# Prompt attention of a decoder step: far scores between the two heads' transposes, exponents after the copies, first bias strip loaded a stage earlier

## The chip, the cores and the metric

The kernel runs on one core of a Trainium2 chip. The metric is the device time of one execution in microseconds (us). The median of three runs is given, and one further execution was profiled. TensorE is called PE in the rows (PEld: its weight loads), VectorE DVE, ScalarE ACT, GpSimd POOL; SP is SyncE, which issues most DMAs here, and SPq, PEq or DVEq is an engine's sequencer.

## What is computed

One layer of a decoder for a prompt of 1024 tokens and a sample group of 8 × 4 tokens. The part that matters here is sparse attention over the prompt: 8 query heads of width 64 on 2 key/value heads, queries in blocks of 128. Each head has three branches, each with a softmax of its own and a relative-position bias, mixed by gates:

```python
o_cmp, o_sel = _cmp_sel_attend(qb, q_pos, kc, vc, ks_blk, vs_blk, rel_bias)  # compressed, selected keys
logits = jnp.einsum('nqghd,nsgd->nghqs', qg, k) * HEAD_DIM ** -0.5 + bias     # window of 512
p = _masked_softmax(logits, mask)
o_win = jnp.einsum('nghqs,nsgd->nqghd', p, v)
return g[..., 0:1] * o_cmp + g[..., 1:2] * o_sel + g[..., 2:3] * o_win
```

With at most 16 blocks of 64 keys in a prompt of 1024, the selected branch takes all keys up to the query: these are the "far" scores below. The window and the compressed keys give the "near" scores.

## The kernel before

`prompt_attention` does 32 steps, one for each (j, i): j is a pair of heads (one for each key/value head, g = 0 and 1), i a block of 128 queries. i rises from 0 to 7 for j = 0, falls for j = 1, rises for j = 2 and falls for j = 3. A step has i + 1 blocks of far keys, up to 5 window blocks and one block of 63 compressed keys, so 3 to 14 blocks.

Each engine has its own hand-written list, and semaphores join them.

- TensorE: `far_scores` (L901) of both heads into PSUM banks 0 to 3, `near_scores` (L913, L917) into the same banks when VectorE has read the far ones, `turn` (L928): transposes of the weighted probabilities of one head, in groups of up to four blocks, through three PSUM banks used in turn, and `multiply` (L941): probabilities times values, both heads. A group of `turn` waits until ScalarE has copied the group three before it.
- VectorE: `far` and `close` (L961) add the bias to the scores, write them to SBUF and keep the minimum; `weigh` (L985, L988) divides by the sums and multiplies by the gates. `far` of step n waits for the transposes of step n − 2, whose buffer it writes.
- ScalarE: `exp` (L1018), three instructions a head, `copy` (L1027, L1030) of the transposed groups to SBUF, and `out` (L1037), the copy of a finished output.
- SyncE: a strip of biases for each j is four transfers from the DRAM tensor bias_rows (L879, L880), two buffers in turn; then the reload of x in three pieces (L885).

The orders, with m the step of the scores and n − 1, n − 2 the steps behind it, are for TensorE: second head's `turn` of m − 2, `near_scores` of m, `multiply` of m − 2, `far_scores` of m + 1, first head's `turn` of m − 1; and for ScalarE: second head's `copy` of m − 2, `exp` of m for the first head, `out` of m − 2, first head's `copy` of m − 1, `exp` of m for the second head.

Ahead of this stage stands `sample_attention`, in a block of its own with a barrier behind it. There SyncE only gathers pages (L295) into the buffer x and another one; the first half's pages lie in x and are last read by the output product L726 of that half, which counts up the semaphore `pv`.

Of the kernel before, what the change touches and what calls it, by code (L numbers as in the profile page):

```python
# [24 lines left out]
P = 128  # L25
# [26 lines left out]
VECS, VECW = 2048, 768  # L52
STRS, STRW = 1920, 640
# [9 lines left out]
O_CP = O_TMP + 2 * D  # L63
# [569 lines left out]
def sample_attention(nc, K, I):  # L633
# [3 lines left out]
    S = K.sem  # L637
    ar = K.big[:, O_HT:BIG]
# [22 lines left out]
    with nc.Block() as block:  # L661
        @block.sync
        def _(sp):
            gather(sp, K, 1, "sel")

        @block.gpsimd
        def _(pool):
# [164 lines left out]

def prompt_attention(nc, K, I):


    S = K.sem
    ar = K.big[:, O_HT:BIG]
    near = [[ar[:, 2560 * g:2560 * g + STRS] for g in range(2)],  # L840
            [ar[:, 5120 + STRS * g:5120 + STRS * (g + 1)] for g in range(2)]]
    inside = [[ar[:, 2560 * g + STRS:2560 * (g + 1)] for g in range(2)],
              [K.top[:, O_CP + 192 + STRW * g:O_CP + 192 + STRW * (g + 1)] for g in range(2)]]
    sc = [[ar[:, 8960 + 1728 * (2 * b + g):8960 + 1728 * (2 * b + g + 1)] for g in range(2)] for b in range(2)]
    pt = [x.rearrange("p (b n) -> p b n", b=14) for x in (K.top[:, O_TMP:O_TMP + 1792], ar[:, 15872:17664])]
    sta = [[ar[:, 17664 + 16 * (2 * b + g):17664 + 16 * (2 * b + g + 1)] for g in range(2)] for b in range(2)]
    strip_came = [S(f"pa_strip{b}") for b in range(2)]
    far_done, far_taken, near_done, near_taken = S("pa_far"), S("pa_far_taken"), S("pa_near"), S("pa_near_taken")
    minima, exps, probs = S("pa_minima"), S("pa_exp"), S("pa_probs")
    factors = S("pa_factors")  # L850
# [22 lines left out]
    with nc.Block() as block:  # L873
        @block.sync
        def _(sp):
            def strip(j):
                for g in range(2):
                    base = (j + 4 * g) * (VECS + VECW)
                    sp.dma_start(near[j % 2][g], bass.AP(K.vec_dram.tensor, base, [[1, P], [1, STRS]])).then_inc(strip_came[j % 2], 16)  # L879
                    sp.dma_start(inside[j % 2][g], bass.AP(K.vec_dram.tensor, base + VECS, [[1, P], [1, STRW]])).then_inc(strip_came[j % 2], 16)  # L880

            strip(0)
            strip(1)
            for a, b in PIECES:
                sp.dma_start(K.XT[:, :, a:b], I["xt"][:, :, a:b]).then_inc(K.x_came, 16)  # L885
            for j in range(2, 4):
                sp.wait_ge(near_taken, 8 * (j - 1))
                strip(j)

        @block.tensor  # L890
        def _(pe):
            def far_scores(n):
                j, i = STEPS[n]
                if n:
                    pe.wait_ge(near_taken, n)
                w = (i + 1) * P
                for x in range(0, w, 512):
                    y = min(x + 512, w)
                    for g in range(2):
                        r = slice(64 * g, 64 * g + 64)  # L900
                        last = nc.tensor.matmul(K.ps[:, 1024 * g + x:1024 * g + y], K.FM[r, j, i * P:(i + 1) * P], K.FM[r, 6, x:y],  # L901
                                                start=True, stop=True)
                last.then_inc(far_done, 1)

            def near_scores(n):
                j, i = STEPS[n]
                pe.wait_ge(far_taken, n + 1)
                lo, w = max(0, i - 4) * P, min(i + 1, 5) * P
                for x in range(0, w, 512):
                    y = min(x + 512, w)  # L910
                    for g in range(2):
                        r = slice(64 * g, 64 * g + 64)
                        nc.tensor.matmul(K.ps[:, 1024 * g + x:1024 * g + y], K.FM[r, j, i * P:(i + 1) * P], K.FM[r, 7, lo + x:lo + y],  # L913
                                         start=True, stop=True)
                for g in range(2):
                    r = slice(64 * g, 64 * g + 64)
                    last = nc.tensor.matmul(K.ps[:, 1024 * g + 640:1024 * g + 640 + NCMP], K.FM[r, j, i * P:(i + 1) * P], K.KCP[r, :],  # L917
                                            start=True, stop=True)
                last.then_inc(near_done, 1)

            def turn(n, g):
                pe.wait_ge(probs, 2 * n + g + 1)
                for k, (_, bl) in enumerate(groups(n)):
                    t = turns[n, g, k]
                    if t >= 3:
                        pe.wait_ge(copied, t - 2)
                    for x, (col, w, _, _) in enumerate(bl):
                        last = nc.tensor.transpose(K.bank[4 + t % 3][:w, x * P:(x + 1) * P], sc[n % 2][g][:, col:col + w], K.ident[:, :])  # L928
                    last.then_inc(turned, 1)

            def multiply(n):
                if n >= 4:
                    pe.wait_ge(o_taken, n - 3)
                gs = groups(n)
                for k, (first, bl) in enumerate(gs):
                    pe.wait_ge(copied, turns[n, 1, k] + 1)
                    for x, (_, w, kind, t) in enumerate(bl):
                        for g in range(2):
                            r = slice(64 * g, 64 * g + 64)
                            v = K.VCP[:NCMP, r] if kind == 2 else K.VT[:, t, kind * KV + 64 * g:kind * KV + 64 * g + 64]  # L940
                            last = nc.tensor.matmul(K.bank[7][r, (n % 4) * P:(n % 4 + 1) * P], v, pt[g][:w, first + x, :],  # L941
                                                    start=first + x == 0, stop=k == len(gs) - 1 and x == len(bl) - 1)
                last.then_inc(pv, 1)

            far_scores(0)
            for m in range(N + 2):
                if m >= 2:
                    turn(m - 2, 1)
                if m < N:
                    near_scores(m)  # L950
                if m >= 2:
                    multiply(m - 2)
                if m + 1 < N:
                    far_scores(m + 1)
                if 1 <= m <= N:
                    turn(m - 1, 0)

        @block.vector
        def _(dve):
# [4 lines left out]
            def far(n, g):  # L964
                j, i = STEPS[n]
                if n >= 2:
                    dve.wait_ge(turned, turns[n - 2, g, len(groups(n - 2)) - 1] + 1)
                w = (i + 1) * P
                return add(sc[n % 2][g][:, 0:w], K.ps[:, 1024 * g:1024 * g + w], near[j % 2][g][:, 895 + w:895:-1], sta[n % 2][g][:, 1:2])

            def close(n, g):
                j, i = STEPS[n]
                s, m, strip = sc[n % 2][g], sta[n % 2][g], near[j % 2][g]
                w = min(i + 1, 5) * P
                top = 992 + P * i
                add(s[:, 1024:1024 + w], K.ps[:, 1024 * g:1024 * g + w], inside[j % 2][g][:, w - 1::-1], m[:, 2:3])
                return add(s[:, 1664:1664 + NCMP], K.ps[:, 1024 * g + 640:1024 * g + 640 + NCMP],
                           strip[:, top:top - 16 * NCMP + 15:-16] if i else strip[:, top::-16], m[:, 0:1])

# [12 lines left out]
            for n in range(N):  # L992
                j, i = STEPS[n]
                if n % 8 == 0:
                    dve.wait_ge(strip_came[j % 2], 64 * (j // 2 + 1))
                dve.wait_ge(far_done, n + 1)
                far(n, 0)
                far(n, 1).then_inc(far_taken, 1)
                if n:
                    weigh(n - 1, 0)  # L1000
                dve.wait_ge(near_done, n + 1)
                close(n, 0).then_inc(minima, 1)
                close(n, 1).then_inc(minima, 1)
                dve.wait_ge(minima, 2 * n + 2)
                dve.sem_inc(near_taken, 1)
                if n:
                    weigh(n - 1, 1)
# [4 lines left out]
        def _(act):  # L1012
# [26 lines left out]
            for m in range(N + 2):  # L1039
                if m >= 2:  # L1040
                    copy(m - 2, 1)
                if m < N:
                    exp(m, 0)
                if m >= 2:
                    out(m - 2)
                if 1 <= m <= N:
                    copy(m - 1, 0)
                if m < N:
                    exp(m, 1)

# [816 lines left out]
def program(nc, I, O):  # L1867
    ctx = ExitStack()
    with ctx:
# [54 lines left out]
        K.cmp_w1_came = [K.sem(f"cmp_w{v}_came") for v in range(2)]  # L1924
        K.sample_came = K.sem("sample_operands")
        K.sample_o = K.big[:, BIG - 256:BIG].rearrange("p (h n) -> p h n", h=2)
        K.pools = {"cmp": I["pool_cmp"], "sel": I["pool_sel"]}
        K.windows = [(K.V[:, 0:4, :], K.V[:, 4:8, :]),
                     tuple(K.big[:, O_HT + 8192 + 2048 * i:O_HT + 10240 + 2048 * i].rearrange("p (n t) -> p n t", n=4) for i in range(2))]
# [218 lines left out]
```

## Time and profile before

| | us |
|---|---|
| median of 3 runs (2200.03 to 2201.2) | 2200.91 |
| the profiled execution | 2200.3 |
| its span, first to last instruction | 2198.5 |
| stage of prompt attention, in the span | about 472 to 792 |

The timeline rows have the start in the span, the time taken, engine, source line, operation, output and inputs with their shapes, and in brackets how long the engine was idle before and who ended that. A row of the timeline can stand for several instructions in a line. Matmul rows overlap, since TensorE pipelines them.

### The profile page before, as it was taken

How to read it: one execution, taken by the hardware profiler on the slowest of the kernel's cores; microseconds unless marked ns; L12 is line 12 of the kernel's file. 1: busy time of each engine (PE TensorE's matmuls, PEld its weight loads, DVE VectorE, ACT ScalarE, POOL GpSimd, SP SyncE). 2: the span in 40 equal slices, each digit the busy share in tenths (PEclk: the TensorE clock that was granted, in tenths of full speed). 3: DMA queues.
4: the chain of work that ended last, by engine and by line, in shares of the span. 5: the costliest groups of instructions: out<-in, count | busy, mean ns of one | idle time of the engine just before them, and what ended most of it. 6: DMA issues, size and time to landing. Idle time of an engine off the chain costs nothing. (4 is left out here: it accounts for less than half of the span.)

```text
span 2198.5 us, 26010 instructions
## 1 busy us (share of the span) xinstructions
PE 1960.7 (89%) x10820; PEld 1546.8 (70%) x10820; DVE 785.3 (36%) x1667; ACT 533.8 (24%) x1182; POOL 251.1 (11%) x108
## 2 busy tenths in 40 slices
PE   7989989558788869989988899499999999999994
PEld 4555548436665646665667366499999999999994
DVE  3001123236576543520023113234434344343446
ACT  2112220016576542001122001221112211112113
POOL 0000000000000000000000001333223332233322
PEclk9999999768899879999999999699999999999997
DMA  5521017642010030041121600111011110111102
GB/s 204 145 80 50 0 40 179 184 145 64 18 49 1 1 134 1 0 153 39 38 115 46 242 1 0 43 58 51 27 39 58 58 51 27 39 58 58 49 14 79
DMA packets 95896, 145.09 MB, mean 66 GB/s; under 512 B 40541, under 2 KB 72349, under 8 KB 93885
## 3 DMA queue, kind: packets, MB, share of 16 engines
q1 hardware_dynamic: 91694, 140.30, 18.7%
q10 hardware_dynamic: 4088, 3.17, 0.5%
q8 instruction: 85, 1.39, 0.3%
q14 instruction: 29, 0.24, 0.0%
HBM read 132.37 MB, written 14.19 MB: 67 GB/s over the span
## 5 line engine op out<-in xcount | busy, mean ns | idle before, releaser
L1691 PE MATMUL ps<-ff_in_high,ff_weights_high 128*128 128x352 f32 x1056 | 341.8, 324 | 18.7 <-POOL ff_weights_low L1650 18.7
L1691 PE MATMUL ps<-ff_in_low,ff_weights_high 128*128 128x352 f32 x1056 | 339.5, 321 | 0.0
L1691 PE MATMUL ps<-ff_in_high,ff_weights_low 128*128 128x352 f32 x1056 | 339.1, 321 | 0.0
L1691 PEld LDWEIGHTS ps<-ff_in_high,ff_weights_high 128*128 128x128 f32 x1056 | 199.0, 188 | 19.7 <-POOL ff_weights_low L1650 19.7
L1691 PEld LDWEIGHTS ps<-ff_in_low,ff_weights_high 128*128 128x128 f32 x1056 | 199.2, 189 | 0.0
L1691 PEld LDWEIGHTS ps<-ff_in_high,ff_weights_low 128*128 128x128 f32 x1056 | 198.7, 188 | 0.0
L1819 DVE TENSOR_TENSOR x<-ps,x 128x352 f32<-128x352 f32 x264 | 138.2, 525 | 154.8 <-PE ps L1708 154.7
L373 PE MATMUL ps<-big 128*128 128x512 f32 (+3 forms) x432 | 160.8, 534 | 6.2 <-DVE top L406 6.2
L1708 PE MATMUL ps<-ff_act_high,ff_down_high 128*128 128x352 f32 x480 | 154.9, 323 | 0.1
L1708 PE MATMUL ps<-ff_act_high,ff_down_low 128*128 128x352 f32 x480 | 153.8, 320 | 0.0
L1708 PE MATMUL ps<-ff_act_low,ff_down_high 128*128 128x352 f32 x480 | 153.8, 320 | 0.0
L373 PEld LDWEIGHTS ps<-big 128*128 128x128 f32 (+1 forms) x432 | 78.8, 183 | 87.2 <-issue 79.9
L1018 ACT ACTIVATE big<-big 128x63 f32<-128x63 f32 (+8 forms) x192 | 114.4, 601 | 78.0 <-DVE big L961 77.7
L1650 POOL TENSOR_TENSOR ff_weights_low<-ff_weights,ff_weights_high 128x1024 fp32r<-128x1024 f32 x44 | 105.4, 2396 | 236.7 <-ACT ff_weights_high L1730 236.7
L1227 PE MATMUL ps<-big 128*128 128x352 f32 x384 | 122.0, 478 | 7.5 <-DVE big L1161 5.5
L1796 DVE TENSOR_SCALAR ff_conv<-ff_row,ff_small 128x1024 f32<-128x1024 f32 x22 | 38.9, 1768 | 250.5 <-ACT ff_row L1747 250.5
L961 DVE CUSTOM_DVE_ANT_0 big<-ps,big 128x63 f32<-128x63 f32 (+8 forms) x160 | 81.7, 536 | 109.5 <-PE ps L928 92.4
L1300 PE MATMUL ps<-big 128*128 128x352 f32 x384 | 115.6, 463 | 1.3 <-PEq L1497 1.3
L265 PE MATMUL ps<-big,top 128*128 128x352 f32 x384 | 115.1, 460 | 0.2 <-DMA top<-in_w_fm 0.2
L1273 PE MATMUL ps<-big,top 128*128 128x352 f32 x384 | 113.8, 459 | 0.0
L1227 PEld LDWEIGHTS ps<-big 128*128 128x128 f32 x384 | 75.4, 198 | 50.6 <-issue 8.1
L1300 PEld LDWEIGHTS ps<-big 128*128 128x128 f32 x384 | 73.7, 192 | 42.6 <-issue 2.7
(274 smaller groups left out, 2878.1 us busy)
## 6 DMA issues: line engine op xcount, KB each, us to landing
ff_weights<-in_w_up SPq DMA_DIRECT2D x22, 512.0 KB, 4.1
ff_weights<-in_w_gate SPq DMA_DIRECT2D x22, 512.0 KB, 4.2
ff_down<-in_w_down SPq DMA_DIRECT2D x22, 512.0 KB, 3.5
x<-in_xt SPq DMA_DIRECT2D x6, 1408.0 KB, 14.3
big<-bias_rows SPq DMA_DIRECT2D x8, 960.0 KB, 7.5
top<-in_mem_kt SPq DMA_DIRECT2D x7, 1024.0 KB, 11.0
big<-in_w_tm SPq DMA_DIRECT2D x8, 652.0 KB, 16.3
top<-in_mem_v SPq DMA_DIRECT2D x5, 1024.0 KB, 17.3
```

The costliest lines, as they stand in the source:

```text
L265: last = nc.tensor.matmul(K.bank[3 * (c % 2) + p][:, 0:b - a], ring[:, c % 2, k, :], K.HT[:, k, a:b], start=k == 0, stop=k == KD - 1)
L373: last = nc.tensor.matmul(K.bank[3 * (t % 2) + s][:r, 0:b - a], K.HT[:, k, t * P:t * P + r], w[:, k, a:b], start=k == 0, stop=k == KD - 1)
L961: return nc.vector.tensor_tensor_reduce(out=out, in0=scores, in1=bias, scale=1.0, scalar=3e38, op0=ALU.add, op1=ALU.min, accum_out=least)
L1018: nc.scalar.activation(s[:, x:y], s[:, x:y], ACT.Exp, bias=m[:, b:b + 1], scale=-1.0, accum_out=m[:, 8 + b:9 + b]).then_inc(exps, 1)
L1227: last = nc.tensor.matmul(K.bank[n % 4][:, 0:b - a], w[:, c, k, :], K.HT[:, k, a:b], start=k == 0, stop=k == KD - 1)
L1273: last = nc.tensor.matmul(K.bank[QB[c % 2][p]][:, 0:b - a], xq_ring[:, c % 2, k, :], K.HT[:, k, a:b], start=k == 0, stop=k == KD - 1)
L1300: last = nc.tensor.matmul(K.bank[n % 4][:, 0:b - a], w[:, c, k, :], K.HT[:, k, a:b], start=k == 0, stop=k == KD - 1)
L1650: nc.gpsimd.tensor_tensor(w_low[:, s], landing[:, s], w_high[:, s], ALU.subtract).then_inc(low_done[s], 1)
L1691: last = nc.tensor.matmul(K.bank[3 * s + x][:, 0:b - a], w[:, s, ws], h[:, k, a:b], start=k + n == 0, stop=k == KD - 1 and n == 2)
L1708: last = nc.tensor.matmul(K.bank[6 + n % 2][:, 0:b - a], w[:, at], x[:, c % SLOTS, a:b], start=e + m == 0, stop=e == 1 and m == 2)
L1796: nc.vector.tensor_scalar(ct[:, 0:SEQ], ext[:, 0:SEQ], w[0], w[3], ALU.mult, ALU.add)
L1819: nc.vector.tensor_tensor(K.XT[:, o, a:b], K.bank[6 + n % 2][:, 0:b - a], K.XT[:, o, a:b], ALU.add).then_inc(down_taken, 1)
```

## The change

Four transfers of the first bias strip move into the block of sample attention, behind a wait for `pv`, to a place in x; the other strips get two other buffers, and the reload of x waits until the first eight steps have read theirs. On TensorE the second head's transposes move up by most of a round, to directly behind the far scores, and the first head's ahead of them. On ScalarE the first head's copies move ahead of the first head's exponents.

```diff
@@ sample_attention, SyncE
             gather(sp, K, 1, "sel")
+            sp.wait_ge(pv, 1)
+            bias_strips(sp, K, 0, *K.first_strips)
@@
+def bias_strips(sp, K, j, near, inside, came):
+
+    for g in range(2):
+        base = (j + 4 * g) * (VECS + VECW)
+        sp.dma_start(near[g], bass.AP(K.vec_dram.tensor, base, [[1, P], [1, STRS]])).then_inc(came, 16)
+        sp.dma_start(inside[g], bass.AP(K.vec_dram.tensor, base + VECS, [[1, P], [1, STRW]])).then_inc(came, 16)
@@ prompt_attention
+    first = K.first_strips
+    second = ([ar[:, STRS * g:STRS * (g + 1)] for g in range(2)],
+              [ar[:, 2 * STRS + STRW * g:2 * STRS + STRW * (g + 1)] for g in range(2)], S("pa_strip1"))
+    third = ([ar[:, 5120 + STRS * g:5120 + STRS * (g + 1)] for g in range(2)],
+             [K.top[:, O_CP + 192 + STRW * g:O_CP + 192 + STRW * (g + 1)] for g in range(2)], S("pa_strip2"))
+    strips = (first, second, third, second)
@@ SyncE
-            strip(0)
-            strip(1)
+            for j in range(1, 3):
+                bias_strips(sp, K, j, *strips[j])
+            sp.wait_ge(near_taken, 8)
             for a, b in PIECES:
                 sp.dma_start(K.XT[:, :, a:b], I["xt"][:, :, a:b]).then_inc(K.x_came, 16)
-            for j in range(2, 4):
-                sp.wait_ge(near_taken, 8 * (j - 1))
-                strip(j)
+            sp.wait_ge(near_taken, 16)
+            bias_strips(sp, K, 3, *strips[3])
@@ TensorE
             far_scores(0)
             for m in range(N + 2):
-                if m >= 2:
-                    turn(m - 2, 1)
                 if m < N:
                     near_scores(m)
                 if m >= 2:
                     multiply(m - 2)
+                if 1 <= m <= N:
+                    turn(m - 1, 0)
                 if m + 1 < N:
                     far_scores(m + 1)
                 if 1 <= m <= N:
-                    turn(m - 1, 0)
+                    turn(m - 1, 1)
@@ ScalarE
             for m in range(N + 2):
                 if m >= 2:
                     copy(m - 2, 1)
+                if 1 <= m <= N:
+                    copy(m - 1, 0)
                 if m < N:
                     exp(m, 0)
                 if m >= 2:
                     out(m - 2)
-                if 1 <= m <= N:
-                    copy(m - 1, 0)
                 if m < N:
                     exp(m, 1)
@@ places
+        K.first_strips = ([x[:, STRS * g:STRS * (g + 1)] for g in range(2)],
+                          [x[:, 2 * STRS + STRW * g:2 * STRS + STRW * (g + 1)] for g in range(2)], K.sem("pa_strip0"))
```

ScalarE, the step with i = 6 of j = 1 (m = 9), before. "big" is the place of the scores (and of the second head's transposed copies), "top" that of the first head's copies and of the outputs, "ps" is PSUM.

```order
L1027 COPY big<-ps 128x512 x3
L1027 COPY big<-ps 128x128
L1030 COPY big<-ps 63x128
L1018 ACTIVATE big<-big 128x896
L1018 ACTIVATE big<-big 128x640
L1018 ACTIVATE big<-big 128x63
L1037 ACTIVATE top<-ps 128x128
L1027 COPY top<-ps 128x512 x3
```

The same place of the changed kernel:

```order
L1032 COPY big<-ps 128x512 x3
L1032 COPY big<-ps 128x128
L1035 COPY big<-ps 63x128
L1032 COPY top<-ps 128x512 x3
L1032 COPY top<-ps 128x128
L1035 COPY top<-ps 63x128
L1023 ACTIVATE big<-big 128x896
L1023 ACTIVATE big<-big 128x640
```

The first head's copies stand ahead of its exponents now; the output copy (L1042 in the changed kernel) and the second head's exponents follow behind.

TensorE between the multiplies of two steps, i = 6 to i = 5 of j = 1, before:

```order
L901 MATMUL ps<-top 128x512 x2
L901 MATMUL ps<-top 128x256 x2
L928 MATMUL ps<-ident,big 128x128 x13
L928 MATMUL ps<-ident,big 63x128
L928 MATMUL ps<-ident,big 128x128 x13
L928 MATMUL ps<-ident,big 63x128
L913 MATMUL ps<-top 128x512 x2
```

And in the changed kernel:

```order
L933 MATMUL ps<-ident,big 128x128 x13
L933 MATMUL ps<-ident,big 63x128
L906 MATMUL ps<-top 128x512 x2
L906 MATMUL ps<-top 128x256 x2
L933 MATMUL ps<-ident,big 128x128 x13
L933 MATMUL ps<-ident,big 63x128
L918 MATMUL ps<-top 128x512 x2
```

The far scores (L901, now L906) have moved from ahead of both heads' transposes to between them.

## Rows read from the trace of the kernel before

**Rows 1.** The page, its head.

```profile
span 2198.5 us, 26010 instructions
```

**Rows 2.** Waits, 472 to 792 us: engine, line, releaser; total us, times, longest.

```profile
DVE big L961 <- PE ps L928: 92.4, 52, 4.4
...
DVE big L961 <- DMA big<-bias_rows: 10.0, 1, 10.0
...
ACT top L1027 <- PE ps L928: 39.4, 32, 2.1
...
PE ps L928 <- ACT big L1027: 14.3, 8, 2.0
PE ps L901 <- DVEq L1005: 3.7, 6, 1.3
```

**Rows 3.** Timeline, the start of the stage.

```profile
472.39 0.36 SPq L879 DMA_DIRECT2D big<-bias_rows  x1
...
472.45 0.49 PE L901 MATMUL ps<-top 64*128 64x128 f32 x4 [0.86 <-PEq L661]
...
482.13 0.29 DVE L961 CUSTOM_DVE_ANT_0 big<-ps,big 128x128 f32<-128x128 f32 x1 [10.00 <-DMA big<-bias_rows]
```

**Rows 4.** Timeline of TensorE and ScalarE, the end of the step m = 9.

```profile
573.85 1.56 PE L901 MATMUL ps<-top 64*128 64x512 f32 x8
575.34 3.41 PE L928 MATMUL ps<-ident,big 128*128 128x128 f32 x26
580.60 0.44 PE L928 MATMUL ps<-ident,big 128*128 128x128 f32 x2 [1.84 <-ACT big L1027]
...
571.27 1.04 ACT L1018 ACTIVATE big<-big 128x896 f32<-128x896 f32 x1 [4.24 <-DVE big L961]
...
576.04 1.74 ACT L1027 COPY top<-ps 128x512 f32<-128x512 f32 x4 [1.79 <-PE ps L928]
...
577.79 1.05 ACT L1018 ACTIVATE big<-big 128x896 f32<-128x896 f32 x1
...
579.97 1.70 ACT L1027 COPY big<-ps 128x512 f32<-128x512 f32 x4
```

**Rows 5.** Timeline of VectorE, second far reading of steps 9 and 10.

```profile
566.27 1.09 DVE L961 CUSTOM_DVE_ANT_0 big<-ps,big 128x896 f32<-128x896 f32 x1 [2.81 <-PE ps L928]
...
581.08 0.96 DVE L961 CUSTOM_DVE_ANT_0 big<-ps,big 128x768 f32<-128x768 f32 x1 [2.84 <-PE ps L928]
```

**Rows 6.** Timeline of sample attention: last page gather, output product of the first half.

```profile
408.35 30.20 SPq L295 DMA_DIRECT2D big<-in_pool_sel  x32
...
447.23 2.00 PE L726 MATMUL ps<-top,big 32*32 32x128 f32 x56
```

**Rows 7.** Groups by line, 472 to 792 us: busy us in all, mean ns of one.

```profile
L1018 ACT ACTIVATE big<-big 128x63 f32<-128x63 f32 (+8 forms) x192 | 114.4, 601 | 78.0 <-DVE big L961 77.7
...
L1037 ACT ACTIVATE top<-ps 128x128 f32<-128x128 f32 x32 | 8.6, 268 | 13.1 <-PE ps L941 13.0
```

**Rows 8.** Timeline of TensorE, far scores of i = 6 and i = 0 (j = 1).

```profile
558.73 1.77 PE L901 MATMUL ps<-top 64*128 64x512 f32 x8
...
627.50 0.49 PE L901 MATMUL ps<-top 64*128 64x128 f32 x4
```

**Rows 9.** Windows: length, busy us (instructions) by engine, granted clock, DMA share, GB/s.

```profile
472.00:475.00 3.00, 0.49 (x4) 0.33 (x4) 0.13 (x1) 0.00 (x0) 0.00 (x0) 1.00 0.54 161
482.00:506.00 24.00, 18.66 (x86) 11.48 (x88) 13.68 (x65) 11.03 (x46) 0.00 (x0) 0.50 0.76 278
554.00:557.00 3.00, 3.00 (x30) 3.00 (x30) 2.82 (x11) 1.84 (x3) 0.00 (x0) 0.50 0.00 0
543.00:627.00 84.00, 69.27 (x642) 52.95 (x636) 45.29 (x142) 52.76 (x153) 0.00 (x0) 0.90 0.10 32
```

More of the change, by code:

```diff
@@ L839, in prompt_attention @@
     ar = K.big[:, O_HT:BIG]
[L840 to L843, printed above, removed]
+    first = K.first_strips
[4 more added lines that the diff above has]
+    strips = (first, second, third, second)
     sc = [[ar[:, 8960 + 1728 * (2 * b + g):8960 + 1728 * (2 * b + g + 1)] for g in range(2)] for b in range(2)]
@@ L846, in prompt_attention @@
     sta = [[ar[:, 17664 + 16 * (2 * b + g):17664 + 16 * (2 * b + g + 1)] for g in range(2)] for b in range(2)]
-    strip_came = [S(f"pa_strip{b}") for b in range(2)]
     far_done, far_taken, near_done, near_taken = S("pa_far"), S("pa_far_taken"), S("pa_near"), S("pa_near_taken")
@@ L875, in _ @@
         def _(sp):
[L876 to L880, printed above, removed]
-            strip(0)
-            strip(1)
+            for j in range(1, 3):
+                bias_strips(sp, K, j, *strips[j])
+            sp.wait_ge(near_taken, 8)
             for a, b in PIECES:
                 sp.dma_start(K.XT[:, :, a:b], I["xt"][:, :, a:b]).then_inc(K.x_came, 16)
-            for j in range(2, 4):
-                sp.wait_ge(near_taken, 8 * (j - 1))
-                strip(j)
+            sp.wait_ge(near_taken, 16)
+            bias_strips(sp, K, 3, *strips[3])
         @block.tensor
@@ L968, in far @@
                 w = (i + 1) * P
-                return add(sc[n % 2][g][:, 0:w], K.ps[:, 1024 * g:1024 * g + w], near[j % 2][g][:, 895 + w:895:-1], sta[n % 2][g][:, 1:2])
+                return add(sc[n % 2][g][:, 0:w], K.ps[:, 1024 * g:1024 * g + w], strips[j][0][g][:, 895 + w:895:-1], sta[n % 2][g][:, 1:2])
             def close(n, g):
                 j, i = STEPS[n]
-                s, m, strip = sc[n % 2][g], sta[n % 2][g], near[j % 2][g]
+                s, m, strip = sc[n % 2][g], sta[n % 2][g], strips[j][0][g]
                 w = min(i + 1, 5) * P
                 top = 992 + P * i
-                add(s[:, 1024:1024 + w], K.ps[:, 1024 * g:1024 * g + w], inside[j % 2][g][:, w - 1::-1], m[:, 2:3])
+                add(s[:, 1024:1024 + w], K.ps[:, 1024 * g:1024 * g + w], strips[j][1][g][:, w - 1::-1], m[:, 2:3])
                 return add(s[:, 1664:1664 + NCMP], K.ps[:, 1024 * g + 640:1024 * g + 640 + NCMP],
@@ L994, in _ @@
                 if n % 8 == 0:
-                    dve.wait_ge(strip_came[j % 2], 64 * (j // 2 + 1))
+                    dve.wait_ge(strips[j][2], 128 if j == 3 else 64)
                 dve.wait_ge(far_done, n + 1)
```

## The prediction

> **What bounds the kernel now.** I went from the page to the list of waits between 472 and 792 us, the stage of prompt attention, then to the timeline of that stage, and last to the windows with the granted clock. The whole span is 2198.5 us [rows 1]; nothing outside the stage and the end of sample attention is touched, so the sum is made on those 320 us. A measurement of this kernel can tell a change of about 0.2% (4.4 us) from none.
>
> The waits show three engines that pass one step round in a circle, none of them full [rows 2]. VectorE waits 92.4 us for transposes (L928), ScalarE 39.4 us for transposes to copy, TensorE 14.3 us in eight waits for ScalarE's copies of the second head. One wait stands apart: 10.0 us for a DMA of bias_rows. It is the start of the stage: SyncE issues the first strip at 472.39, the first far scores are out at 472.45 + 0.49 = 472.94, and VectorE starts at 482.13 [rows 3].
>
> Then I followed one step with i falling from 7 to 6, from VectorE's second far reading at 566.27 to the next at 581.08: 14.81 us [rows 5]. Read the end of it in [rows 4, 5]. TensorE has finished the multiplies at 573.85 and starts far scores, 1.49 us until its transposes at 575.34. ScalarE starts to copy at 576.04, 0.70 later; copies until 577.79 (1.75); then the exponents of the second head, until 579.97 (2.18); then the first copy of the second head. This frees the PSUM bank on which the last group of transposes waits: it starts 0.63 after 579.97, at 580.60, and VectorE reads 0.48 later. From 573.85 that is 1.49 + 0.70 + 1.75 + 2.18 + 0.63 + 0.48 = 7.23 us, and every part is on the path. The exponents of the first head (from 571.27, the same shapes) are **not** on it: they run under the multiplies. This is the point at which the change bites.
>
> **The change part by part.**
>
> *First strips.* After the change SyncE waits for the first half's output product of sample attention and then issues the four transfers of the first strip. That product is done by 447.23 + 2.00 = 449.23, and SyncE's page gather ended at 408.35 + 30.20 = 438.55, so nothing else is queued behind the new wait [rows 6]. Before, the first strip needed 482.13 − 472.39 = 9.74 us to be there, with the second strip behind it in the queue; from 449.23 it lands near 459, some 13 us before it is read. VectorE can then start at 472.94 and a hand-over: 482.13 − 472.94 = 9.19, I take **−9.1 us**. The reload of x now waits for eight steps, and is not read before the stage is over; the second and third strips go out at the stage's start and have eight steps before use; the last waits for step 16 and has eight steps as well. All of this costs nothing under that cover; without it one strip costs at most the 9.7 us just read.
>
> *Order of TensorE and ScalarE with i falling.* The far scores move behind the first head's transposes, out of the chain above: they save 1.49 in the step read. But ScalarE now copies the first head **before** it takes the first head's exponents. Those exponents and the output copy (L1037) thereby stand between the copies and the second head's exponents, and enter the chain. The same step becomes 0.70 + 1.75 + 2.18 + 0.27 + 2.18 + 0.63 + 0.48 = 8.19: +0.96 us. Meanwhile TensorE has the far scores and three groups of transposes to do, about 3 us; it waits for the bank all the same.
>
> For all falling steps: exponents take 114.4 us for 64 heads [rows 7], each of the eight sizes eight times, so one run of eight steps holds 114.4 / 8 = 14.3 us of one head's exponents, and 8 × 0.268 = 2.1 of output copies: 16.4 enter. The far scores that leave are those of the next step, 1.77 at i = 6 falling evenly to 0.49 at i = 0 [rows 8], 7 × (1.77 + 0.49) / 2 = 7.9, and 0.49 for the rising run's first: 8.4. The run j = 1 loses 16.4 − 8.4 = 8.0; j = 3 has no far scores after it and loses 8.5. Sum **+16.5 us**. Bounds: if only the eight steps in which TensorE waited for a copy [rows 2] pay, 8 × 0.96 = 7.7; above, 16.5 and the clock below.
>
> *The same with i rising.* In the first three steps of j = 2 the waits are as in the end of j = 1, and the exchange costs the mean of that run, 1.0 each, less where the chain passes over VectorE: I take **+2**, bounds 0 and 3. In the other rising steps the first head's transposes move forward into TensorE's wait for VectorE's near readings. That wait is 3.7 us, in six waits [rows 2]: I take all of it, **−3.7**, bounds 0 and twice that, because the slow first steps of j = 0 hold more.
>
> *Clock.* The granted clock of TensorE is 0.50 (1.2 GHz) from 554 to 557, after the waits of the falling step, and 0.90 as a mean from 543 to 627 [rows 9]: a fifth of 84 us at the lower level, 16.8 us that do 8.4 us of work at the upper. The wait for the bank grows by about 1 us on 3 (1.84 in [rows 4] and the wait for VectorE behind it), and so may this share: a third of 8.4 is 2.8 in one run, 5.6 in two; several steps are at 1.2 GHz already, so I take half, **+3**. Bounds −9 and +8. The lower one is the start of the stage: the clock is 1.00 from 472 to 475 and 0.50 from 482 to 506, behind the wait for the strip. Without that wait it may stay up, and half of TensorE's 18.66 us there, 9, is at stake; I take nothing of it, since in the smallest steps TensorE still waits for VectorE in each. The upper one is such a share grown by half in both runs. The Trainium skill ("TensorE: Matmul & The Clock Gate", section on HAM oscillation) speaks against this change here: where each round of a loop has a wait that is long enough, the clock falls anew in every round. By that rule every falling step would run slow, and the sum would be that of rival C, 2223.4, in place of 2209.6. The trace agrees in part: the clock does fall after such a wait, but four fifths of the stretch are at the upper level.
>
> The sum: −9.1 + 16.5 + 2 − 3.7 + 3 = +8.7 us. The profiled execution took 2200.3, 0.6 below the median of the runs, 2200.91. On that median: **2209.6 us**, 0.4% slower.
>
> **The rivals.**
>
> *A, faster.* The far scores between the two heads' transposes give ScalarE the time to free the banks, and TensorE's 14.3 us of waits for copies vanish, with the strip and the 3.7: 2200.9 − 9.1 − 14.3 − 3.7 = 2173.8. For it: a bank is then wanted 1.5 us later. Against it: between the copies of the two heads stand 2.18 + 0.27 + 2.18 = 4.6 us of ScalarE, and TensorE fills only 3 of them. It decides from the point where two heads' exponents are shorter than far scores and three groups; at i = 6 they are not, and with smaller i the far scores shrink faster. Chance 0.11.
>
> *B, no change.* The exchange costs only where TensorE was seen to wait for a copy: −9.1 + 7.7 − 3.7 + 3 = −2.1, 2198.8. For it: VectorE's waits are more than ScalarE's, so some steps may not run over ScalarE. Against it: ScalarE waited for transposes before the copies in 32 places, one in each step [rows 2]. Chance 0.12.
>
> *C, much slower.* Each longer wait brings the clock down for longer: the lower level's share doubles in both falling runs: 2 × 8.4 = 16.8 in place of 3, 2223.4. For it: 0.50 comes after each long wait seen. Against: the waits grow by a third only. Chance 0.08.
>
> *D, the strip brings nothing*, because the stage's start is held by something that the DMA wait hides, or the strip comes late after all: 2218.7. Against it: far scores are there at 472.94. Chance 0.05.
>
> **How the numbers follow.** My forecast has 0.64, with 2204 to 2215 as its own range (the bounds of the terms taken one at a time). The range 2198 to 2220 adds B and D, 0.81 in all. Faster is A, 0.11; no change is B, 0.12; the forecast, C and D are slower, 0.77.
>
> **What would show it.** VectorE's first reading comes near 473 and the wait for bias_rows is gone. In a falling step ScalarE waits for transposes with the first head's exponents still ahead of it; TensorE's wait for the copy of the second head grows from 1.84 to about 3 us; the step from i = 7 to 6 grows from 14.8 to 15.5 to 16. Wrong it is if falling steps get shorter than 14 us, if TensorE's waits for copies go, or if the first reading stays behind 480.

## The result, and the profile after

The changed kernel takes 2214.64 us (median of 4 runs, 2213.46 to 2216.64) against 2200.8 for the kernel before (4 runs, 2200.03 to 2201.2): ratio 1.0064, 95% interval 1.0047 to 1.0082. It is 13.8 us slower. Its profiled execution took 2214.99. In it the source lines of this stage have numbers five higher than before (far scores L906, near scores L918 and L922, transposes L933, multiplies L946, bias additions L966, exponents L1023, copies L1032 and L1035, output copy L1042).

The head of its page, which answers to [rows 1]:

```profile
span 2213.2 us, 26011 instructions
```

The start of the stage in its timeline (start, us, engine, line, operation, idle before), which answers to [rows 3]:

```profile
450.50 0.36 SPq L841 DMA_DIRECT2D x<-bias_rows  x1
...
473.56 0.49 PE L906 MATMUL ps<-top 64*128 64x128 f32 x4 [0.86 <-PEq L661]
...
474.22 0.29 DVE L966 CUSTOM_DVE_ANT_0 big<-ps,x 128x128 f32<-128x128 f32 x1 [0.97 <-PE ps L906]
```

The first strip is issued at 450.50, and VectorE reads 0.66 us after the far scores began, not 9.68 as in [rows 3]. That part of the change did what it says. (The far scores themselves begin 1.11 later than before; this lag stands already in sample attention, which the change does not touch but for SyncE's queue.)

The waits of the stage, 472 to 806 us (engine, line, releaser; total us, times, longest), against [rows 2]:

```profile
ACT top L1032 <- PE ps L933: 130.1, 32, 8.7
DVE big L966 <- PE ps L906: 75.9, 32, 4.1
...
DVE big L966 <- PE ps L933: 36.6, 25, 3.8
PE ps L918 <- DVE big L966: 28.2, 32, 1.3
...
PE ps L933 <- ACT big L1032: 22.3, 8, 2.9
ACT big L1023 <- DVE big L966: 17.4, 1, 17.4
...
PE ps L946 <- ACT big L1032: 15.8, 14, 2.8
```

A second wait of TensorE for ScalarE, ahead of the multiplies, was small in the kernel before:

```profile
PE ps L941 <- ACT big L1027: 3.4, 4, 1.5
```

The wait for bias_rows is gone. ScalarE's wait for transposes has grown from 39.4 to 130.1, because it now waits there with the first head's exponents still undone, and its wait for scores ahead of the exponents has shrunk from 77.7 [rows 7] to 17.4, a single wait at the start. TensorE's eight waits for the second head's copies have grown from 14.3 to 22.3, half as long again. Its waits for the same copies ahead of the multiplies (L946) have grown more, from 3.4 in four to 15.8 in 14: the prediction has no such wait. VectorE's wait for transposes, 92.4 before, is now shared between far scores (75.9) and transposes (36.6): 112.5.

The falling step that the prediction read, from VectorE's second far reading of step 9 to that of step 10 [rows 4, 5], now looks like this. TensorE:

```profile
567.01 1.77 PE L933 MATMUL ps<-ident,big 128*128 128x128 f32 x14
568.71 1.56 PE L906 MATMUL ps<-top 64*128 64x512 f32 x8
570.20 1.53 PE L933 MATMUL ps<-ident,big 128*128 128x128 f32 x12
574.59 0.44 PE L933 MATMUL ps<-ident,big 128*128 128x128 f32 x2 [2.86 <-ACT big L1032]
```

ScalarE:

```profile
567.70 1.73 ACT L1032 COPY top<-ps 128x512 f32<-128x512 f32 x4 [8.59 <-PE ps L933]
...
569.45 1.05 ACT L1023 ACTIVATE big<-big 128x896 f32<-128x896 f32 x1
...
571.63 0.27 ACT L1042 ACTIVATE top<-ps 128x128 f32<-128x128 f32 x1
571.79 1.05 ACT L1023 ACTIVATE big<-big 128x896 f32<-128x896 f32 x1
...
573.95 1.70 ACT L1032 COPY big<-ps 128x512 f32<-128x512 f32 x4
```

VectorE, the second far readings of steps 9 and 10:

```profile
558.36 1.09 DVE L966 CUSTOM_DVE_ANT_0 big<-ps,big 128x896 f32<-128x896 f32 x1 [3.65 <-PE ps L933]
...
575.06 0.96 DVE L966 CUSTOM_DVE_ANT_0 big<-ps,big 128x768 f32<-128x768 f32 x1 [3.78 <-PE ps L933]
```

The step has grown from 14.81 to 16.70. From the start of the first head's transposes (567.01): 0.69 to the copy, 1.75 of copies, 2.18 of the first head's exponents, 0.16 of output copy, 2.16 of the second head's exponents, 0.64 to the released group, 0.47 to VectorE: 8.05. The prediction worked out 8.19 for this chain, and 7.23 for the one before. So 0.82 of the 1.89 is the new order. The other 1.07 lies ahead of 567.01, in the near scores and multiplies, where the granted clock is 0.50; a later experiment, with the clock kept up, splits the step into order and clock. Windows of the changed kernel (stretch, length, busy us and instructions of PE, PEld, DVE, ACT, POOL, then granted clock as a share of full speed, DMA share, GB/s):

```profile
559.00:565.00 6.00, 5.48 (x38) 4.34 (x40) 4.54 (x16) 0.11 (x1) 0.00 (x0) 0.50 0.00 0
567.00:573.00 6.00, 4.73 (x36) 3.47 (x34) 0.97 (x2) 5.30 (x15) 0.00 (x0) 1.00 0.01 3
```

The lower level, 0.50 (1.2 GHz), holds after the longer wait of the step before, and ends before the chain begins.

Over the whole stage, from one second far reading of VectorE to the next (us; "order before" is the first experiment with ScalarE's order, "copies between" the one with the copies between the exponents):

| steps | before | changed | order before | copies between |
|---|---|---|---|---|
| 1 to 7, i rising | 55.76 | 54.52 | 54.07 | 54.02 |
| 8 to 15, i falling | 91.74 | 100.54 | 77.15 | 74.65 |
| 16 to 18, first of j = 2 | 14.92 | 17.30 | 13.72 | 13.08 |
| 19 to 23, i rising | 41.26 | 41.58 | 39.44 | 39.43 |
| 24 to 31, i falling | 91.64 | 101.54 | 77.17 | 74.65 |
| sum | 295.32 | 315.48 | 261.55 | 255.83 |

From the last of these readings to the last output copy it is another 11.95 us before and 14.11 in the changed kernel. The two falling runs as windows, before and then changed:

```profile
538.10:629.84 91.74, 75.68 (x710) 58.01 (x710) 51.29 (x160) 58.60 (x170) 0.00 (x0) 0.91 0.09 30
686.02:777.66 91.64, 75.58 (x710) 56.78 (x710) 51.34 (x161) 58.61 (x170) 0.00 (x0) 0.91 0.00 1
```

```profile
528.96:629.50 100.54, 78.30 (x710) 60.10 (x710) 51.38 (x160) 56.23 (x165) 0.00 (x0) 0.88 0.13 44
688.38:789.92 101.54, 79.29 (x710) 60.59 (x710) 51.38 (x161) 56.24 (x165) 0.00 (x0) 0.87 0.00 1
```

TensorE does the same 710 matmuls and transposes in each. They keep it busy 2.6 and 3.7 us longer in the changed kernel, where it is more often at the lower level: 6.3 of the two runs' 18.7 us is an estimate of what the clock adds.

The books of the profiled executions: start +1.1, strip −9.0, the table +20.2, the tail +2.2, behind the stage +0.3: +14.7, which is 2213.2 − 2198.5.

### The profile page after: what moved, and what is told of

It is laid out like the page before. It is cut to its first block and busy times, and to the rows that moved or that the text cites. A ratio compares the mean times of both kernels' runs of the same rounds, so it can differ in the third digit from the quotient of the medians.

```text
span 2213.2 us, 26011 instructions
## 1 busy us (share of the span) xinstructions
PE 1970.1 (89%) x10820; PEld 1552.5 (70%) x10820; DVE 785.6 (35%) x1667; ACT 528.0 (24%) x1182; POOL 252.3 (11%) x108
## 5 line engine op out<-in xcount | busy, mean ns | idle before, releaser
L1824 DVE TENSOR_TENSOR x<-ps,x 128x352 f32<-128x352 f32 x264 | 138.1, 524 | 154.9 <-PE ps L1713 154.8
L1023 ACT ACTIVATE big<-big 128x63 f32<-128x63 f32 (+8 forms) x192 | 114.3, 604 | 17.4 <-DVE big L966 17.4
L1232 PEld LDWEIGHTS ps<-big 128*128 128x128 f32 x384 | 75.4, 198 | 50.7 <-issue 8.1
L946 PE MATMUL ps<-top 128*64 128x128 f32 (+1 forms) x592 | 90.4, 310 | 18.4 <-ACT big L1032 15.8
L966 DVE CUSTOM_DVE_ANT_0 big<-ps,big 128x63 f32<-128x63 f32 (+8 forms) x128 | 65.7, 542 | 108.8 <-PE ps L906 64.3
```

The lines of the kernel that those rows point to most:

```text
L966: return nc.vector.tensor_tensor_reduce(out=out, in0=scores, in1=bias, scale=1.0, scalar=3e38, op0=ALU.add, op1=ALU.min, accum_out=least)
L1023: nc.scalar.activation(s[:, x:y], s[:, x:y], ACT.Exp, bias=m[:, b:b + 1], scale=-1.0, accum_out=m[:, 8 + b:9 + b]).then_inc(exps, 1)
L1232: last = nc.tensor.matmul(K.bank[n % 4][:, 0:b - a], w[:, c, k, :], K.HT[:, k, a:b], start=k == 0, stop=k == KD - 1)
L1824: nc.vector.tensor_tensor(K.XT[:, o, a:b], K.bank[6 + n % 2][:, 0:b - a], K.XT[:, o, a:b], ALU.add).then_inc(down_taken, 1)
```

## The experiments

The theory: the first head's exponents and the output copy now lie between the two heads' copies and are paid in each falling step, while the far scores leave the chain. Rivals: the far scores' new place is what hurts (TensorE's order); or the lower clock is most of the loss.

**The first strip alone.** The kernel before, with its orders, and the early strip with its buffers:

```diff
+            sp.wait_ge(pv, 1)
+            bias_strips(sp, K, 0, *K.first_strips)
...
-            strip(0)
-            strip(1)
+            for j in range(1, 3):
+                bias_strips(sp, K, j, *strips[j])
```

> The kernel before with the early first strip and the new strip buffers alone; both orders as before. The chain theory (the loss comes from the orders) and its rivals all expect VectorE's first reading under 1 us after the first far scores and the 9.0 us that the changed kernel's trace shows for this wait: 2200.8 - 9.0 = 2191.8. If the stage's first steps only give the time back later (slower transfers, clock), it is near 2200.

Measured: 2189.2 us (4 runs, 2185.68 to 2192.48) against 2200.26, ratio 0.9946 (0.9925 to 0.9966): −11.1. The strip brings its 9 us and, by the median, a little more. The four runs lie in two pairs, near 2185.8 and near 2192.5 (the profiled one), so the gain is 8 to 14 us and the median stands between. In the profiled run the first steps were faster too (steps 1 to 4 together 22.69 for 27.58 before), at a higher clock than the 0.50 of [rows 9]:

```profile
482.00:506.00 24.00, 18.61 (x144) 11.93 (x144) 18.41 (x75) 15.73 (x59) 0.00 (x0) 0.87 0.46 174
```

In that run the stage began some 5 us later than before (first far scores at 477.84, 472.45 before), which takes back as much; why is open. Rival D is out.

**ScalarE's order of before in the changed kernel.**

```diff
                     copy(m - 2, 1)
-                if 1 <= m <= N:
-                    copy(m - 1, 0)
                 if m < N:
                     exp(m, 0)
                 if m >= 2:
                     out(m - 2)
+                if 1 <= m <= N:
+                    copy(m - 1, 0)
```

> The changed kernel with ScalarE's order of before; strips and TensorE's order as changed. Chain theory: the first head's exponents run under the multiplies again, and the far scores stay out of the chain, so falling steps lose 1.49 to 0.49 us against before (16 us in 16 steps) besides the strip's 9: 2200.8 - 9 - 16 = about 2176, less if the clock falls less often. Rival, TensorE's order is what costs: no better than the changed kernel, about 2214. Rival, clock alone: between the two, near 2200.

Measured: 2156.85 us (4 runs, 2155.26 to 2157.99), ratio 0.9804 (0.9788 to 0.9821). That is 43 us under the kernel before, strip included, and 58 under the changed one. The same step of its timeline, ScalarE and then TensorE:

```profile
557.14 1.73 ACT L1032 COPY top<-ps 128x512 f32<-128x512 f32 x4 [0.30 <-PE ps L933]
...
561.07 1.70 ACT L1032 COPY big<-ps 128x512 f32<-128x512 f32 x4
```

```profile
561.71 0.44 PE L933 MATMUL ps<-ident,big 128*128 128x128 f32 x2 [0.53 <-ACT big L1032]
```

From copy to copy it is 3.93 us, and 6.25 in the changed kernel (567.70 to 573.95): the 2.32 between are one head's exponents and the output copy. TensorE waits 0.53 instead of 2.86, and its clock does not fall in the falling steps:

```profile
545.00:600.00 55.00, 48.30 (x497) 36.80 (x495) 34.50 (x109) 41.81 (x122) 0.00 (x0) 1.00 0.03 10
```

So the far scores between the two heads' transposes are a gain, as long as the exponents stay where they were. More was gained than expected: the falling steps, 8 to 15 and 24 to 31, are at the upper level throughout, and TensorE is busy 67.64 us in each run where it was 75.68 and 75.58 before.

**TensorE's order of before in the changed kernel.**

```diff
             for m in range(N + 2):
+                if m >= 2:
+                    turn(m - 2, 1)
                 if m < N:
                     near_scores(m)
                 if m >= 2:
                     multiply(m - 2)
-                if 1 <= m <= N:
-                    turn(m - 1, 0)
                 if m + 1 < N:
                     far_scores(m + 1)
                 if 1 <= m <= N:
-                    turn(m - 1, 1)
+                    turn(m - 1, 0)
```

> The changed kernel with TensorE's order of before; strips and ScalarE's order as changed. Chain theory: far scores and the first head's exponents both stand in the chain, so the far scores' 16 us come on top of the changed kernel: 2214.6 + 16 = 2231 or more. Rival, TensorE's order is what costs: the loss goes and the strip's 9 us remain, about 2192 to 2200.

Measured: 2267.39 us (2 runs), ratio 1.0306 (1.0286 to 1.0327). Its waits:

```profile
ACT top L1032 <- PE ps L933: 181.7, 32, 9.9
DVE big L966 <- PE ps L933: 150.5, 52, 5.8
...
PE ps L933 <- ACT big L1032: 33.1, 8, 4.4
```

With the strip in all four, the two orders make a square: both old 2189.2, TensorE's new 2156.85, ScalarE's new 2267.39, both new 2214.64. ScalarE's new order costs 78 with TensorE's old one and 58 with its new one; TensorE's new order gains 32 and 53. These prices hold the clock too: over steps 1 to 31 of the profiled runs TensorE's busy time, for the same instructions, is 240.0, 228.5, 265.7 and 251.1 us in the four, so that an estimated 23 to 26 us of what ScalarE's order costs, and 11 to 15 of what TensorE's gains, is clock. The rest goes to the order. The rival that the far scores' place hurts has fallen.

**One more ScalarE copy behind the first head's exponents**, in both kernels: 32 copies of up to 640 columns into unused memory, 18.7 us of ScalarE's time in all.

```diff
                                          accum_out=m[:, 8 + b:9 + b]).then_inc(exps, 1)
+                if g == 0:
+                    w = min(i + 1, 5) * P
+                    if n:
+                        act.wait_ge(extra, n)
+                    nc.scalar.copy(ar[:, 17728:17728 + w], K.FM[:, 6, 0:w]).then_inc(extra, 1)
```

In the changed kernel:

> The changed kernel with one more ScalarE copy behind the first head's exponents in each step, 0.40 to 0.82 us by the size of the window, 5.5 us for eight steps and 22 us for all 32; it writes a place that nothing reads. Chain theory: the first head's exponents are on the path in nearly every falling step and the small rising ones, so 12 to 22 us show: 2227 to 2237. Rival, ScalarE's order is not on the path: under 4 us, about 2215 to 2218.

In the kernel before:

> The kernel before with the same additional ScalarE copy, 22 us in all, behind the first head's exponents. Chain theory: there they run under the multiplies, so nearly nothing shows, 2200 to 2204. Rival, ScalarE is simply loaded too much in both orders: as much as in the changed kernel, +21 us, about 2221.

Measured: 2235.64 us (2 runs), which is 21.0 over the changed kernel's 2214.64 (ratios to the kernel before 1.0162, 1.0141 to 1.0184, and 1.0064); and 2199.67 (8 runs) in the kernel before, ratio 1.0003 (0.9993 to 1.0013). The same work costs, as a whole, about as much as it takes in the one and nothing in the other. By steps it is less even. In the falling runs of the profiled execution the copies take 9.7 us and the steps grow by 9.2 (100.54 to 104.59 and 101.54 to 106.67), while TensorE's busy time stays (157.6 and 158.0). Steps 1 to 7 grow by 1.7 and the tail by 3.4. Steps 16 to 23 grow by 9.75, and of that 8.9 is TensorE busy longer at a lower clock; the changed kernel, then with the copies:

```profile
629.50:688.38 58.88, 46.69 (x434) 32.22 (x434) 42.45 (x160) 41.77 (x153) 0.00 (x0) 1.00 0.12 46
```

```profile
634.29:702.92 68.63, 55.55 (x434) 37.90 (x434) 42.50 (x161) 45.02 (x160) 0.00 (x0) 0.85 0.12 39
```

So it is shown for the falling steps that the work is paid nearly in full, and not for the rising ones. The waits of the changed kernel with the copies, and then of the kernel before with them:

```profile
ACT top L1038 <- PE ps L934: 138.1, 32, 8.6
...
PE ps L934 <- ACT big L1038: 27.3, 8, 3.5
```

```profile
ACT top L1033 <- PE ps L929: 30.9, 32, 2.0
...
PE ps L929 <- ACT big L1033: 14.3, 8, 1.9
```

In the kernel before the copies went into idle time: ScalarE's wait for transposes shrank from 39.4 [rows 2] to 30.9, and TensorE's wait for copies stayed at 14.3. In the changed kernel TensorE's wait grew from 22.3 to 27.3, and ScalarE's own did not shrink (130.1 to 138.1).

**Both heads' copies between the two heads' exponents.** What lies between the two copies can be taken out of it altogether:

```diff
-                if m >= 2:
-                    copy(m - 2, 1)
-                if 1 <= m <= N:
-                    copy(m - 1, 0)
                 if m < N:
                     exp(m, 0)
                 if m >= 2:
                     out(m - 2)
+                if 1 <= m <= N:
+                    copy(m - 1, 0)
+                    copy(m - 1, 1)
                 if m < N:
                     exp(m, 1)
```

> The run with ScalarE's order of before, but with the second head's copies moved up too, between the first head's output copy and the second head's exponents. Chain theory: the last group of the second head's transposes then waits only for copies and not for 2.2 us of exponents, in the steps with four groups (8 of them, about 1.5 us each, and less waiting of the multiplies in the others): 2156.85 - 12 = 2145 or less. Rival: the second head's exponents come later and VectorE's weighting waits for them instead, no better than 2157.

Measured: 2149.56 us (4 runs, 2148.11 to 2151.45), ratio 0.9777 (0.976 to 0.9795): the fastest of all, some 5 us above what was expected, and faster than both kernels. ScalarE in the same step:

```profile
556.83 1.73 ACT L1032 COPY top<-ps 128x512 f32<-128x512 f32 x4 [0.30 <-PE ps L933]
...
560.02 1.73 ACT L1032 COPY big<-ps 128x512 f32<-128x512 f32 x4 [1.32 <-PE ps L933]
```

Now ScalarE waits 1.32 for the second head's transposes, not TensorE for ScalarE: the banks are free in time. The step gains only another 0.74 (10.95 for 11.69), so something else sets its end now; what that is was not followed up. VectorE's wait for far scores is the largest of its stage (50.5 us in 30 waits).

**Idle transposes in TensorE's wait.** To split clock and order, TensorE transposes the identity into an unused part of PSUM where it waits to transpose the second head's last group, for n = 7, 8, 9 and 23, 24, 25 (VectorE's readings two steps later wait for it; the group of n = 6 and 22 is left as it was): 24 times in the changed kernel, 15 times in the kernel before.

```diff
                     t = turns[n, g, k]
+                    if g == 1 and k == 3 and n % 16 in (7, 8, 9):
+                        for _ in range(24):
+                            nc.tensor.transpose(K.ps[:, 1920:2048], K.ident[:, :], K.ident[:, :])
```

In the changed kernel:

> The changed kernel with 24 idle transposes of the identity (about 2.6 us at the upper clock) before the last group of the second head's transposes, in six falling steps (7, 8, 9 and 23, 24, 25); they fill TensorE's wait for the copy and write PSUM columns that nothing reads. Clock theory: the granted clock stays up in steps 9 to 11 and 25 to 27, near scores and multiplies there save about 1.5 us each, 2214.6 - 9 = about 2206. Rival, the order alone: no gain or, where the transposes outlast the wait, a loss, 2214 to 2220.

In the kernel before:

> The kernel before with 15 such transposes (about 1.6 us) at the same place. Clock theory for the difference of the two kernels: it gains less than the changed kernel does, about 5 us, 2195. If the clock costs both the same, it gains as much, about 2191.

Measured: 2208.0 us (3 runs, 2204.31 to 2211.81), ratio 1.0041 (1.0019 to 1.0063), in the changed kernel, near what was expected, though its interval overlaps that of the changed kernel without them (1.0047 to 1.0082); and 2185.25 (2 runs), ratio 0.994 (0.9918 to 0.9961), in the kernel before, 13 us less than without and more than either theory expected. Without them the clock from 570 to 606 and from 727 to 762 is 0.84 and 0.90 in the kernel before, 0.86 and 0.85 in the changed one. Windows of the changed kernel with them, then of the kernel before with them:

```profile
570.00:606.00 36.00, 31.91 (x331) 25.69 (x329) 19.79 (x60) 22.04 (x63) 0.00 (x0) 1.00 0.00 1
727.00:762.00 35.00, 30.90 (x323) 24.79 (x320) 19.78 (x60) 21.40 (x63) 0.00 (x0) 1.00 0.01 2
```

```profile
570.00:606.00 36.00, 32.62 (x337) 25.17 (x333) 21.30 (x63) 24.35 (x70) 0.00 (x0) 1.00 0.01 1
727.00:762.00 35.00, 31.55 (x327) 24.72 (x327) 21.33 (x77) 25.86 (x78) 0.00 (x0) 1.00 0.00 1
```

Here both kernels have the upper level throughout (1.00, 2.4 GHz), and their steps can be laid side by side (us):

| step | before | changed | before, filled | changed, filled | order before |
|---|---|---|---|---|---|
| 10 | 14.81 | 16.70 | 13.18 | 14.03 | 11.69 |
| 11 | 15.28 | 16.33 | 12.45 | 13.41 | 11.17 |
| 12 | 11.18 | 11.19 | 9.58 | 9.56 | 9.57 |
| 10 to 12, 26 to 28 | 82.44 | 88.47 | 70.42 | 74.00 | 64.87 |

In step 10 at one clock, the kernel with ScalarE's old order and TensorE's new one takes 11.69; far scores in the chain make it 13.18, which is 1.49 more and the very term of the prediction; exponents and output copy in the chain make it 14.03, which is 2.34 more, against the 2.32 read above. The exchange is 0.85. Over the six steps the changed kernel is 3.58 slower at the upper clock and 6.03 slower as it is: the clock adds 2.45 there. For the other ten falling steps there is only the estimate above, 6.3 of 18.7 for all sixteen. By both the rival that clock is most of the loss has fallen, although the clock by itself costs 12.0 us in these six steps of the kernel before and 14.5 in those of the changed one.

## Why the prediction was right, point by point

The forecast of 2209.6 lies 5.0 us under the measured 2214.64, which is just inside its own range of 2204 to 2215. The lower end of that range does not follow from the stated bounds: one term at a time they give 2197.6 (clock), 2200.8 (falling steps) and 2205.9 (rising steps). The direction and the chain of the step that was read are right; part of the nearness is luck, as the terms show.

*First strips*: predicted −9.1; 9.68 − 0.66 = 9.0 from the start of the far scores to the first reading, and −11.1 for the strip alone. Right; the reload of x and the other strips cost nothing that shows.

*Falling i*: predicted +16.5 for the exchange and +3 for clock, 19.5 in all. Measured: 100.54 − 91.74 = 8.8 for the first run, 101.54 − 91.64 = 9.9 and 2.2 in the tail for the second: 20.9. That the two sums are so near is luck: by TensorE's busy time the clock is about 6.3 of it, twice the predicted 3, and the exchange about 14.6, less than 16.5. That the order costs is shown by ScalarE's old order (58 us back) and by the extra copies in the falling steps (9.2 us against none); the chain that was read is shown part by part in step 10, which grew to 16.70 where 15.5 to 16 was expected, the excess being mostly clock.

By single steps the even exchange does not hold. The chain over the PSUM bank exists only where TensorE waits for a copy before its last transposes, eight times in all. Step 12 shows no loss (11.18 and 11.19, and none at the upper clock either). In steps 13 to 22 the path is another, which the prediction did not see: the second head's copies, now behind both heads' exponents, come late for TensorE's multiplies (in step 13, for example):

```profile
605.48 0.29 PE L946 MATMUL ps<-top 128*64 128x128 f32 x1 [0.84 <-ACT big L1032]
```

In steps 13, 14, 16 and 17 this wait is 0.84, 1.08, 1.47 and 1.26 us longer than in the run with ScalarE's old order, and the steps are 0.92, 1.16, 1.47 and 1.25 longer. Step 15 and step 31, with i = 0, cost 2.9 each against the kernel before (6.03 to 8.95, 6.04 to 8.98), where the prediction had about 1. The same wait stands there, 1.4 us, and the clock falls behind it (mean 0.81 in both steps, 1.00 before):

```profile
783.69 0.44 PE L946 MATMUL ps<-top 128*64 128x128 f32 x1 [1.39 <-ACT big L1032]
```

```profile
784.00:787.00 3.00, 3.00 (x32) 2.97 (x28) 1.18 (x4) 0.19 (x2) 0.00 (x0) 0.50 0.02 5
```

These errors cancel in the sum, by luck.

*First three steps of j = 2*: predicted +2; 17.30 − 14.92 = 2.4.

*Other rising steps*: predicted −3.7; measured −1.24 (steps 1 to 7) and +0.32 (19 to 23), so −0.9. **This term came out smaller than forecast.** The relief is there, but ScalarE's order takes it back: with ScalarE's old order the same steps are 55.76 − 54.07 = 1.7 and 41.26 − 39.44 = 1.8 shorter, 3.5 in all. That this is close to the 3.7 is partly chance: TensorE's waits for VectorE (L901, now L906) went from 3.7 in six only to 1.5 in two, and step 1 was at a mean clock of 0.78 for 0.50. The step of the prediction that failed is that it let ScalarE's order bite in the rising steps only at the start of j = 2. It costs in the others too: steps 19 to 22 take 6.06, 7.32, 8.44 and 9.51 us with it and 5.33, 6.59, 8.02 and 9.25 without. The differences, 0.73, 0.73, 0.42 and 0.26, are near TensorE's waits before the multiplies, 0.84, 0.66, 0.34 and 0.20, and the run with ScalarE's old order has no such wait in these steps.

*Clock*: predicted +3; 2.45 by the filled steps in six of sixteen falling steps, and about 6.3 by busy time in all of them, so it was sized at half. The predicted 8.4 us of work lost in a run was well read: TensorE is busy 75.68 us in it, and 67.64 in the run that stays at the upper level. The start of the stage gave next to nothing, as assumed: the mean clock of steps 1 to 7 is 0.81 for 0.79 before (with the strip alone it was 0.93, and 4.9 us came). Rival C, a doubled share, did not come: the clock of the falling runs went from 0.91 to 0.88 and 0.87, that is a share of 18% at the lower level to 24 and 26%. Nor is its 2223.4, which the prediction gave for every falling step running slow as well, the price of that: it doubles a share of a fifth only. The Trainium skill ("TensorE: Matmul & The Clock Gate", section on HAM oscillation) says that a recurring wait brings the clock down anew in each round, and advises, for thin matmuls that wait for DMAs, to restructure the loop so that the engine stays warm. Here the waits are for another engine, and the runs agree with the thought: the falling steps in which the waits were filled, and all of those of the two runs in which they were shortened, are at 1.00. They agree with the rule in part: each of the four waits of 1.6 us or more in a falling run of the kernel before is followed by a step with a mean clock of 0.78 to 0.89, but no falling step is at the lower level from end to end.

The terms as measured: −9.0 + 20.9 + 2.4 − 0.9 = +13.4, and the medians say +13.8. *Rival A* was right in half of its thought: the far scores between the transposes do let TensorE's waits for copies go (3.4 us in eight waits with ScalarE's old order, for 14.3), but only if the exponents stay out. *Rival B* fell because steps in which TensorE had waited for no copy before (13 and 14, +0.87 and +0.83) pay too, by the new wait ahead of the multiplies. What no case of the prediction had: that the two orders could be taken apart, and that TensorE's alone, with the strip, makes the kernel 2% faster.

## What to carry to other kernels

Where one engine has a list of its own, ask of each entry what stands between the last input and the next thing that another engine waits for; work that runs inside a wait is hidden, the same work behind it is paid (the extra copies in the falling steps, 9.7 us: 0 in the one place, 9.2 in the other). Look for more than one place where late work is waited for: here the late copies held the transposes in the large steps and the multiplies in the small ones. Judge the halves of a two-engine reorder each by itself: here one half was worth −32 to −53 us and the other +58 to +78, clock included, and together they looked like a small loss. Then try the order that puts nothing between: 2149.56.

## What the runs showed of the hardware that was not expected

Useless transposes make the kernel before faster: 15 of them in each of six waits take 13 us off (2185.25 for 2198.26). The net gain in the steps is the six steps' 12.0, less 2.4 in two steps ahead of them that were more at the lower clock and got longer (9 and 25: 16.11 and 16.33 for 15.04 each, mean clock 0.79 for 0.89), and another 4 us in the first steps of the stage, which the edit does not touch; that part is not the transposes' doing, as far as the runs show.

The level at the stage's start is not fixed by the program alone, as far as these runs tell: steps 3 and 4 have a mean clock of 0.50 and 0.73 in the kernel before and 0.50 and 0.75 in the changed one, but 1.00 and 1.00 with the strip alone and in the kernel before with the idle transposes, whose code up to there is that of the kernel before. Why was not tried. In the changed kernel, filled, the lower level turned up at a new place, steps 18 and 19 (7.24 and 8.83 for 5.22 and 6.06), which took back part of the gain; the changed kernel with the extra copies has it there too (7.57 and 8.80):

```profile
641.00:653.00 12.00, 11.34 (x47) 5.99 (x47) 5.71 (x24) 6.50 (x27) 0.00 (x0) 0.50 0.00 1
```
